# Dense weight units loaded by two transfers each instead of four

**Profiler page.** How to read it: one execution, slowest core, us unless ns; L and a number is a source line. 1 busy time by engine, 2 the same in 40 slices (tenths; PEclk the granted TensorE clock), 3 DMA queues, 4 the chain that set the end, 5 groups by cost and what they waited for, 6 DMA issues and landing times.

```text
span 2072.8 us, 32791 instructions; the slowest of 8 cores (2061.9 to 2072.8 us)
## 1 busy us (share of the span) xinstructions
PE 1880.7 (91%) x12892; PEld 1026.0 (50%) x12892; DVE 877.4 (42%) x1345; ACT 441.2 (21%) x693; POOL 285.4 (14%) x564
## 2 busy tenths in 40 slices
PE   6999999889999999999979978889889889888886
PEld 3444444664444444444666555455455455455452
DVE  5721211220533023031555655556555555556555
ACT  6642026872120110100321011011011011011010
POOL 0122122211231111111101100111111101111110
PEclk9999999999999999999999999999999999999998
DMA  9999999999989999899999999999999999999996
GB/s 259 213 118 126 121 129 124 123 111 127 123 131 138 138 137 138 132 225 166 134 139 180 212 203 196 210 203 197 210 203 197 209 205 198 209 203 199 208 204 220
DMA packets 57351, 358.39 MB, mean 173 GB/s; under 512 B 10417, under 2 KB 10673, under 8 KB 24497
## 3 DMA queue, kind: packets, MB, share of 16 engines
q0 software_dynamic: 50576, 319.98, 93.0%
q1 hardware_dynamic: 6626, 36.31, 5.4%
HBM read 603.84 MB, written 72.35 MB: 326 GB/s over the span
## 4 chain that ended last, share of the span: by engine, by line
PE 57%; DMA 38%; issue 3%; DVE 1%; ACT 0%; DVEq 0%; POOLq 0%; SPq 0%; ACTq 0%
DMA arena<-wx 35%; PE ps L753 11%; PE ps L783 5%; PE ps L589 5%; PE ps L768 5%; PE ps L885 5%; PE ps L571 4%; PE ps L930 3%; PE ps L692 3%; PE ps L707 3%; PE ps L627 3%; PE ps L866 2%; PE ps L662 2%; PE ps L642 2%; DMA arena<-xo 1%
## 5 line engine op out<-in xcount | busy, mean ns | idle before, releaser
L1408 DVE TENSOR_TENSOR arena<-arena,ps 128x1024 f32<-128x1024 f32 x240 | 293.0, 1221 | 214.2 <-PE ps L930 213.7
L885 PE MATMUL ps<-arena 128*128 128x512 bf16 x1024 | 281.3, 402 | 107.6 <-DMA arena<-wx 105.1
L930 PE MATMUL ps<-arena 128*128 128x512 bf16 x960 | 265.6, 402 | 0.0
L866 PE MATMUL ps<-arena 128*128 128x128 bf16 x4096 | 243.0, 221 | 6.3 <-DVE arena L1390 3.3
L866 PEld LDWEIGHTS ps<-arena 128*128 128x128 bf16 x4096 | 235.0, 99 | 6.5 <-issue 6.5
L885 PEld LDWEIGHTS ps<-arena 128*128 128x128 bf16 x1024 | 100.3, 102 | 256.0 <-issue 161.0
L753 PE MATMUL ps<-arena 128*128 128x512 bf16 x1024 | 222.0, 379 | 0.0
L410 POOL DMA_DIRECT2D arena<-wx x131 | 69.7, 535 | 746.1 <-PE ps L917 380.8
L416 POOL DMA_DIRECT2D wb<-wx x244 | 119.0, 506 | 362.5 <-PE ps L783 89.9
L930 PEld LDWEIGHTS ps<-arena 128*128 128x128 bf16 x960 | 98.8, 103 | 128.1 <-issue 26.0
L753 PEld LDWEIGHTS ps<-arena 128*128 128x128 bf16 x1024 | 100.1, 98 | 120.1
(11 more groups left out here) (196 smaller groups left out, 1859.2 us busy)
## 6 DMA issues: line engine op xcount, KB each, us to landing
arena<-wx POOLq DMA_DIRECT2D x131, 1024.0 KB, 26.0
wb<-wx POOLq DMA_DIRECT2D x244, 256.0 KB, 26.8
arena<-wb POOLq DMA_DIRECT2D x61, 1024.0 KB, 26.8
arena<-wd POOLq DMA_DIRECT2D x104, 512.0 KB, 19.3
arena<-xo SPq DMA_DIRECT2D x16, 1024.0 KB, 18.8
arena<-xp SPq DMA_DIRECT2D x8, 1024.0 KB, 14.7
out<-arena SPq DMA_DIRECT2D x8, 1024.0 KB, 7.0
arena<-g2B SPq DMA_DIRECT2D x1, 1024.0 KB, 28.5
```

The source lines that it names most:

```text
L866: t = e.matmul(psG[:, cc * 128:(cc + 1) * 128], mT[:, c_, j * 128:(j + 1) * 128], Sm[:, j, :], start=(j == 0), stop=(j == 7))
L885: t = e.matmul(ps[:, bank, :], XeT[ex % 2][:, c_, :], w3[:, k, :], start=(c_ == 0), stop=(c_ == 15))
L930: t = e.matmul(ps[:, 2 * hf + nn, :], SgT[x % 8][:, j, :], Yb[x % 4][:, n * 512:(n + 1) * 512], start=(q == 0), stop=(q == 1))
L1408: e.tensor_tensor(out=x1[:, j, hf * 1024:(hf + 1) * 1024], in0=x1[:, j, hf * 1024:(hf + 1) * 1024], in1=psf(2 * hf, 2), op=ALU.add).then_i ...
```

**Starting point.**

- median of the timed runs: 2074.18 us (lowest 2072.07)
- profiled execution, its own time: 2074.34 us
- its span (slowest core): 2072.8 us
- spans of the 8 cores: 2061.9 to 2072.8 us
- TensorE matmuls busy: 1880.7 us, 91%
- chain that ended last, shares: TensorE 57%, DMA 38%
- transfers of dense weights (`arena<-wd`): 104, 512 KB each, 19.3 us from issue to landing
- transfers of copies (`wb<-wx`): 244, 256 KB each, 26.8 us
- transfers of expert weights (`arena<-wx`): 131, 1024 KB each, 26.0 us
- packets of all DMA: 57351, 24497 of them under 8 KB

**Task.**

```python
h = rms_norm(x, norm1_g[l])
z = h @ w_in[l]                       # u, v, q, k, va, f, gates
...
y_sgu = chunked_sgu(u, v, ...) @ w_proj_sgu[l]
y_fox = forgetting_attention(q, k, va, f_logit, ...) @ w_proj_fox[l]
x = x + (g_sgu * y_sgu + g_fox * y_fox) @ w_out[l]
h2 = rms_norm(x, norm2_g[l])
x = x + hierarchical_moe(h2, ...)     # 32 experts: (silu(xi @ w_g) * (xi @ w_u)) @ w_d
```

**Change tried.** Units 1 to 25 are loaded by two transfers of 128 rows of 4096 elements, where there were four of 2048. Unit 0 keeps its four pieces and their semaphores. Each transfer adds 16 to the slot's semaphore, so the count that the matmuls wait for goes from 64 to 32 for each unit. Bytes, slots, the moment of issue and the 61 copies with their order stay.

```diff
         def w16(u):
-            return slot16[u % 3], s_w16[u % 3], 64 * (u // 3 + (1 if u % 3 else 0))
+            return slot16[u % 3], s_w16[u % 3], 32 * (u // 3 + (1 if u % 3 else 0))
...
                 if u >= 3:
                     e.wait_ge(dense[u - 3][0], dense[u - 3][1])
                 dst = slot16[u % 3].rearrange("p k n -> p (k n)")
-                for q in range(4):
+                for q in range(4 if u == 0 else 2):
                     if u == 0:
                         e.wait_ge(s_xs[(2, 3, 4, 0)[q]], (16, 16, 16, 32)[q])
-                    e.dma_start(out=dst[:, q * 2048:(q + 1) * 2048], in_=wd_d[u][:, q * 2048:(q + 1) * 2048]).then_inc(s_w16[u % 3] if u else s_wk[q], 16)
+                        e.dma_start(out=dst[:, q * 2048:(q + 1) * 2048], in_=wd_d[u][:, q * 2048:(q + 1) * 2048]).then_inc(s_wk[q], 16)
+                    else:
+                        e.dma_start(out=dst[:, q * 4096:(q + 1) * 4096], in_=wd_d[u][:, q * 4096:(q + 1) * 4096]).then_inc(s_w16[u % 3], 16)
```

**Outcome.** The edit cost 0.64% of the run time.

The kernel after took 2086.31 us (median of 4 runs, 2082.95 to 2088.09), against 2073.12 us before (lowest 2071.88): a ratio of 1.0064, 95% interval 1.0044 to 1.0084. It is slower by 0.6%, some 13 us. Some runs of the kernel before took 2158 to 2268 us, with a part of the chip at a lower clock, and the ratios leave such runs out.

The account below looks back on a forecast made before the run. The prediction took TensorE, not the dense loads, as the limit where those loads run. It summed 0 us on the dense path, 0 on the expert path and -3 to +3 in the opening to 2073 us, range 2064 to 2081 us.

Parts of the forecast that it names:

- the later units are covered: Dense path: two units of matmuls, 55.25 us, lie between a load's issue and use, against a 19.3 us median landing; 0 us.
- longer rows take a little less DMA time: Gates and projections, where DMA is full: half as many rows, twice as long, save some DMA time; TensorE gains nothing.
- the expert stage stays as it is: Expert stage, its chain being expert-weight loads from 1149 us: same transfers, start set by the matmuls; 0 us.
- the 28 us of GpSimd's issues are off the chain: GpSimd: 50 of 104 issues removed, 0.557 us each, 28 us, none on the chain; copies start about 1.1 us earlier.
- the term of the opening: Opening, 50 to 95 us: the only part that can move, by between -3 and +3 us.
- the idle 4.7 us of TensorE: Opening, 50 to 95 us: TensorE idle 4.7 us, mostly behind a 21.07 us load of x sharing engines with units 1 and 2.
- The adverse way: Opening and later units: longer rows take turns from x, half as slow again (+10 us), plus some late-unit stops; near 2090 us.
- stops at late units: Dense path: a landing like the longest, 56.9 us against 55.25 us of cover, stops TensorE some times at 1.7 us.

**Why the prediction was wrong.**

**Main cause.** The dense loads of units 1 and 2 run beside the loads of x, in another queue but on the same DMA engines, which are full (1.04 of their time from 50 to 95 us). With rows of 4096 elements the dense queue took a larger part, and the last tile of x was ready 10.1 us later (86.7 to 96.8 us, median of the cores). ScalarE, which takes its instructions in order, stood at the squares of x meanwhile, and TensorE waited behind it for the squares of its K results, 10.9 us in all on core 2 against nothing of the kind before. The V projection began 11.5 us later. Putting these two units back to four transfers alone brought the time to a ratio of 1.000 to the kernel before; four transfers with rows of 4096 kept the loss (1.0050), two transfers with rows of 2048 had none (0.9995). With long rows everywhere but these two units issued only when x had landed, the ratio was 0.9993.

**That the later units are covered** was right. The prediction held that two units of matmuls, 55.25 us, lie between issue and use. From the V projection to the experts the two kernels took 894.9 and 893.7 us, and the longest landing of a dense load after was 53.2 us on the slowest core. No core waited for a dense load after the V projection had begun. That longer rows take a little less DMA time was right too, and worth nothing: the packets of the software queue took 94.0% of the engines' time before and 92.2% after, on core 2.

**That the expert stage stays as it is, and that the 28 us of GpSimd's issues are off the chain,** were right: GpSimd was busy 26.7 us less, and no stage behind the opening shows it.

**The step that failed** is the term of the opening: "Only the opening can move", sized between -3 and +3 us. It measured +11.5 us. The prediction took the idle 4.7 us of TensorE there as the size of what could move, and read them as mostly a wait for x. On that core 2.4 of them were two pauses of 1.2 us behind a copy by VectorE, which the cores have whether x is late or not, and 1.2 us were behind ScalarE and so behind x. There was almost nothing to win. And idle time says what waiting costs now, not what it can come to: x arrived just in time, with 0.6 us of waiting ahead of each of the last two squares on core 2, and on core 7, the slowest, a load of x of 21 us stood on the chain. A stretch with full DMA engines, two queues at work and no spare time for one of them had nothing to absorb a shift.

**The adverse way was named rightly and weighed too low.** It said that the longer rows would take a larger turn from x, with x half as slow again, +10 us, and some stops at late units, ending near 2090 us. The first half is what happened, at that size: the last x tile took 21.1 us before and 30.2 us after on the same core 7, 1.4 times as long. The stops at late units did not happen. That 2090 us came near the measured 2086.31 us is in part luck, since it counted stops that were not there. It stood outside the range given, 2064 to 2081 us, although nothing in the profile spoke against it.

**The clock's part.** While TensorE starved, its granted clock fell: from 90 to 100 us on core 2 it was 0.66 of full speed and from 100 to 110 us 0.78, instead of 1.00, and a group of 16 matmuls took 5.15 us where such a group took 3.45 to 3.61 us, part of it at the lower level of 1.2 GHz.

```profile
core 2: us, PE busy (x) PEld busy (x) DVE busy (x) ACT busy (x) POOL busy (x), PEclk, DMA share, GB/s
...
90.00:100.00 10.00, 6.68 (x31) 3.58 (x32) 4.40 (x4) 2.57 (x7) 1.66 (x4) 0.66 1.08 165
100.00:110.00 10.00, 3.82 (x23) 2.13 (x22) 5.06 (x5) 6.04 (x10) 0.00 (x0) 0.78 0.20 41
110.00:120.00 10.00, 10.00 (x42) 4.23 (x41) 0.75 (x1) 3.16 (x6) 1.30 (x3) 0.87 0.08 13
```

That is 1.5 to 1.7 us in this one group, close to the 11.5 - 10.1 = 1.4 us by which the V projection is later than x was. The other cores go the same way: after, it is 81.1 us from the last square of x to the V projection on the two cores whose clock was full from 95 us on, and 81.9 to 83.9 us on the six whose clock was not. Before, it is 81.1 to 82.1 us on seven cores at full clock, and 83.9 us on the one whose clock fell (to 0.50 from 95 to 100 us). Short waits for dense weights lie in the same stretch, and no run separates them from the clock. The same lines show the other side: when x had landed the DMA engines stood nearly empty, 0.20 and 0.08, because the copies wait for the matmuls.

**The queues.** That x slowed by 13.7 us on core 2 with its own transfers unchanged is the sharing of engines at work. By the Trainium skill, page DMA: Bandwidth & Descriptors, section Issuing engines are not separate DMA queues, transfers started by the scalar, sync or gpsimd engine run on the same 16 DMA engines and interleave; this trace agrees, with 18.9 us become 32.6. The same page, section Queues, rings and completion order, has each engine take turns between queues by packets of several descriptors (orders to move bytes). The runs agree as far as a turn holds a number of rows that does not depend on how rows are grouped into transfers: four transfers of 64 long rows lost as much as two of 128, and two with 256 short rows lost nothing. As an estimate from the landings (medians of the eight cores): beyond the 5.8 us that the last x tile took with nothing beside it, on another chip, it took 13.3 us more beside rows of 2048 elements and 24.3 us more beside rows of 4096, 1.8 times for rows twice as long. That fits turns of equal numbers of rows; it does not show them, and how many rows a turn holds, no run here shows.

**What to carry to other kernels.**

When two queues are at work at once and the DMA engines are full, the row length of one is the priority of the other: look at what the other queue brings and how much slack it has before rows are made longer, and measure by landing times, since total bytes and busy share stay the same. An engine's idle time bounds what can be won in a stretch, not what can be lost there. Fewer and larger transfers are worth nothing where neither issue nor landing is on the chain.

**What the runs showed of the hardware.**

- A transfer that shares full engines can land 5 times later than alone: the last x tiles took 6.0 us with nothing beside them, 18.9 us beside dense rows of 2048 elements, and 32.6 us beside rows of 4096 (one core each, and the first on another chip; medians of the eight cores 5.8, 19.1 and 30.1 us).
- The gain of one queue and the loss of the other need not look alike: the slowest piece of unit 1 landed 4.8 us sooner, the last x tile 13.7 us later, while the time by which both units and x had landed moved by about 2 us (98.8 to 100.9).
- The effect did not grow further: rows of 8192 elements held x back no more than rows of 4096 (last square at 95.9 us, and 95.5 us in the kernel with four transfers of long rows). With either, x landed about when both units had, so no dense bytes were left to go ahead of it; that this is the reason is an argument.
- An engine can pass on a wait for data that it needs and another does not: with x late, TensorE stood 10.9 us for squares of its own results, because ScalarE takes its instructions in order and stood at x (core 2).
